# Feed-forward block of a hybrid layer: down projection after all gate and up pairs, in groups of four blocks with seven products

## The diff under test

All ten gate and up pairs of the chunks from the second on now run one after the other, without a down projection between them. VectorE leaves the hidden block (the product of the two) unsplit, and SyncE stores it in DRAM (`spill_f`). After the last up pair, the down projection of the first eight of these ten chunks is done in four groups of two chunks: four blocks of 128 hidden channels are read back (`load_f`), and 2 x 2 blocks (256 output channels, 512 hidden channels, 1056 tokens) are computed with seven products of half the former length, four output pairs for each group (`down_out`). VectorE makes the sums and low parts of the hidden blocks for a group (`down_sum`, `down_lo`), those of the next group during the second to fourth output pair of the group before, and adds the parts of every output pair into `hT` (`take_out`): four out of copies that ScalarE made of PSUM (`keep_out`), three straight from PSUM. The weights' sums and low parts are GpSimd's (`duo_low`). The last two chunks are read back too, and multiplied at the end as before.

```diff
-N_LOOP = (FCH - 3) // 2
+N_GU = FCH - 1
+N_PAIR = 2 * N_GU
+GROUPS = (N_GU - 2) // 2
+DUOS = 2 * GROUPS
+OUTS = 2 * DUOS
+FB_DOWN = PB_DOWN = 7 * N_PAIR
...
+        def pair_banks(p):
+            return (0, 2, 1) if p % 2 else (1, 3, 0)
+        def down_hi(g, j):
+            at = 14 * (g % 2) + 2 * j
+            return op_hi[:, at:at + 2, :]
+        def down_low(g, j, of_a, of_b):
+            if g % 2 == 0:
+                return of_a[:, 2 * j:2 * j + 2, :]
+            return of_a[:, 14 + 2 * j:16 + 2 * j, :] if j < 2 else of_b[:, 2 * j - 4:2 * j - 2, :]
+        def f_block(h, t):
+            return f_raw[:, 2 * h:2 * h + 2, t * HALF:(t + 1) * HALF]
...
+            def spill_f(c):
+                for q in (C11, C22, C12, C21):
+                    m, h = quarter(q)
+                    if q == C21:
+                        sp.wait_ge(c_taken, 8 * c + 4 + C21)
+                    else:
+                        sp.wait_ge(f_ready, 3 * c + q)
+                    sp.dma_start(f_dram[(2 * c + m) * P:(2 * c + m + 1) * P, h * HALF:(h + 1) * HALF],
+                                 at_quarter(gs, q)).then_inc(f_out, 16)
+            def load_f(g):
+                if g:
+                    sp.wait_ge(down_t, 4 * g)
+                    sp.wait_ge(down_lo_ready, 7 * (g - 1) + 3)
+                else:
+                    sp.wait_ge(tile_done, T_DOWN + 8)
+                sp.wait_ge(f_out, 64 * (2 * g + 2))
+                sp.dma_start(f_raw[:, :, :], f_dram[4 * g * P:4 * (g + 1) * P, :].rearrange("(k p) t -> p k t", p=P)).then_inc(
+                    f_in, 16)
...
-            def down(p, f, s0, d, n):
...
+                    product(j, (7 * p + i) % 4, (qb, qc, qb, qa, qb, qc, qb)[i], i in (0, 1, 3), fresh)
+            def down_out(o):
+                p, d, u, g = N_PAIR + o, o // 2, o % 2, o // 4
+                qa, qb, qc = pair_banks(p)
+                for i, j in enumerate((B11, T1, T2, B21, T3, B22, T4)):
+                    if i == 0:
+                        if o > 1:
+                            pe.wait_ge(down_added, 7 * (o - 2) + ADD_B)
+                        else:
+                            pe.wait_ge(c_taken, 4 * (p - 2) + C21)
+                    if i in (1, 3):
+                        if o:
+                            pe.wait_ge(down_added, 7 * (o - 1) + (ADD_A if i == 1 else ADD_C))
+                        else:
+                            pe.wait_ge(c_taken, 4 * (p - 1) + (C11 if i == 1 else C12))
+                    if i in (2, 4, 6):
+                        pe.wait_ge(copied, 4 * p + (S_COPY if i == 2 else U2_COPY if i == 4 else U3_COPY))
+                    if u == 0:
+                        pe.wait_ge(piece_lo, FB_DOWN + 7 * d + i + 1)
+                    if o % 4 == 0:
+                        pe.wait_ge(down_lo_ready, 7 * g + DOWN_LOWS.index(j) + 1)
+                    out = couple((qb, qc, qb, qa, qb, qc, qb)[i])
+                    wh, wl = duo_hi(7 * d + i), duo_low_at(d, i)
+                    xh, xl = down_hi(g, j), down_low(g, j, low_a, low_b)
+                    for k in range(2):
+                        cols = slice((2 * k + u) * P, (2 * k + u + 1) * P)
+                        for step, (w, x) in enumerate(((wh, xh), (wh, xl), (wl, xh))):
+                            for b in range(2):
+                                mm = pe.matmul(out[:, b, :], w[:, cols], x[:, k, b * HB:(b + 1) * HB],
+                                               start=(i in (0, 1, 3) and k == 0 and step == 0), stop=(k == 1 and step == 2),
+                                               skip_group_check=True)
+                    mm.then_inc(prod_done, 1)
...
-            for i in range(N_LOOP):
...
+            for p in range(N_PAIR):
+                pair(p, p == 0)
+            for o in range(OUTS):
+                down_out(o)
...
+            for o in range(OUTS):
+                g, d, u = o // 4, o // 2, o % 2
+                qa, qb, qc = pair_banks(N_PAIR + o)
+                if o == 0:
+                    act.wait_ge(f_ready, 3 * N_GU)
+                before = 7 * (o - 1)
+                more = g + 1 < GROUPS
+                keep_out(o, part_s, qb, 1, before + ADD_S if o else None)
+                if u and d + 1 < DUOS:
+                    duo_high(d + 1, 1)
+                if o == OUTS - 2:
+                    last_high(1, 0)
+                keep_out(o, part_5, qc, 2, before + ADD_5 if o else None)
+                if u and d + 1 < DUOS:
+                    duo_high(d + 1, 2)
+                elif o % 4 == 2 and more:
+                    down_high(g + 1, T1)
+                elif o == OUTS - 4:
+                    last_f_high(0)
+                elif o == OUTS - 2:
+                    last_high(1, 1)
+                keep_out(o, part_u, qb, 3, before + ADD_U2 if o else None)
+                if u and d + 1 < DUOS:
+                    duo_high(d + 1, 3)
+                    duo_high(d + 1, 4)
+                elif o % 4 == 2 and more:
+                    down_high(g + 1, T2)
+                elif o == OUTS - 4:
+                    last_f_high(1)
+                elif o == OUTS - 2:
+                    last_high(0, 0)
+                keep_out(o, part_g, qb, 5, before + ADD_U3 if o else None)
+                if u:
+                    if d + 1 < DUOS:
+                        duo_high(d + 1, 5)
+                        duo_high(d + 1, 6)
+                elif d + 1 < DUOS:
+                    duo_high(d + 1, 0)
+                if o % 4 == 1 and more:
+                    for j in (B11, B21, B22):
+                        down_high(g + 1, j)
+                if o % 4 == 2 and more:
+                    down_high(g + 1, T3)
+                    down_high(g + 1, T4)
+                if o == OUTS - 4:
+                    last_f_high(2)
+                    last_f_high(3)
+                if o == OUTS - 2:
+                    last_high(0, 1)
...
+            def duo_low(d):
+                st, s0, f = duo_st(d), 4 * (N_PAIR + d), FB_DOWN + 7 * d
+                a11, a12, a21, a22 = [raw_piece(st, m, h) for m in range(2) for h in range(2)]
+                s1, s2, s3 = [duo_raw(d, i) for i in (1, 2, 5)]
+                pool.wait_ge(pair_in[st], 32 * (N_GU + d // 2 + 1))
+                if d == 1:
+                    pool.wait_ge(f_out, 64 * N_GU)
+                pool.tensor_tensor(s1, a21, a22, ALU.add).then_inc(sums_ready, 1)
+                pool.wait_ge(sums_ready, s0 + 1)
+                pool.tensor_tensor(s2, s1, a11, ALU.subtract).then_inc(sums_ready, 1)
+                pool.tensor_tensor(a21, a11, a21, ALU.subtract).then_inc(sums_ready, 1)
+                pool.wait_ge(sums_ready, s0 + 2)
+                pool.tensor_tensor(s3, a12, s2, ALU.subtract).then_inc(sums_ready, 1)
+                pool.wait_ge(sums_ready, s0 + 4)
+                for i in range(7):
+                    pool.wait_ge(piece_hi, f + i + 1)
+                    raw = duo_raw(d, i)
+                    pool.tensor_tensor(duo_low_at(d, i), raw, duo_hi(7 * d + i), ALU.subtract).then_inc(piece_lo, 1)
+            for p in range(N_PAIR):
+                pair_low(p)
+            for d in range(DUOS):
+                duo_low(d)
...
+            def down_sum(g, j):
+                if g == 0:
+                    dve.wait_ge(prod_done, 7 * (N_PAIR - 1) + j // 2 + 1)
+                elif g > 1:
+                    dve.wait_ge(prod_done, duo_done(2 * g - 3, 1, 6))
+                else:
+                    dve.wait_ge(prod_done, PB_DOWN)
+                dve.wait_ge(f_in, 16 * (g + 1))
+                if j in (T2, T4):
+                    dve.wait_ge(down_t, 4 * g + {T2: 1, T4: 2}[j])
+                a, b = {T1: (f_block(0, 1), f_block(0, 0)), T2: (f_block(1, 1), down_low(g, T1, raw_a, raw_b)),
+                        T3: (f_block(1, 1), f_block(0, 1)), T4: (f_block(1, 0), down_low(g, T2, raw_a, raw_b))}[j]
+                tt_(down_low(g, j, raw_a, raw_b), a, b, SUB).then_inc(down_t, 1)
+            def down_lo(g, j):
+                dve.wait_ge(down_hi_ready, 7 * g + DOWN_LOWS.index(j) + 1)
+                if j in (T1, T2, T3, T4):
+                    dve.wait_ge(down_t, 4 * g + {T1: 2, T2: 4, T3: 3, T4: 4}[j])
+                    src = down_low(g, j, raw_a, raw_b)
+                else:
+                    src = {B11: f_block(0, 0), B21: f_block(1, 0), B22: f_block(1, 1)}[j]
+                tt_(down_low(g, j, low_a, low_b), src, down_hi(g, j), SUB).then_inc(down_lo_ready, 1)
+            def add_out(o, q, part, src, copies=None, products=None, after=None):
+                if copies is not None:
+                    dve.wait_ge(copied, 4 * (N_PAIR + o) + copies)
+                if products is not None:
+                    dve.wait_ge(prod_done, PB_DOWN + 7 * o + products)
+                if after is not None:
+                    dve.wait_ge(down_added, after)
+                out = down_at(o, q)
+                if part:
```

(249 more changed lines are left out.)

270 lines of the change are left out of this document (77 added, 193 removed).

## What the kernel has to compute

```python
n2 = rmsnorm(h, g_ffn[l])
h = h + (jax.nn.silu(n2 @ w_ffn_gate[l]) * (n2 @ w_ffn_up[l])) @ w_ffn_down[l]
...
y = rmsnorm(h, g_final)
```

## Where the time went without the edit

| | before |
|---|---|
| median of three runs, us | 1277.1 (1276.15 to 1277.25) |
| profiled execution, span, us | 1273.1 |
| TensorE matmul busy, us | 1242.9 (98%) |
| VectorE busy, us | 699.3 (55%) |
| ScalarE busy, us | 408.9 (32%) |
| GpSimd busy, us | 548.9 (43%) |
| mean granted TensorE clock | 0.994 |
| stretch 860 to 920 us: TensorE / VectorE / ScalarE / GpSimd busy, us of 60 | 60.0 / 26.7 / 19.2 / 35.1 |
| GpSimd, low part of a piece of weights, 128x512: one, ns | 1444 and 1363 |
| largest shares of the chain of waits | TensorE 85%, VectorE 10% |

### One profiled run, no edit

How to read it: one execution, slowest core, us unless ns; L and a number is a source line. 1 busy time by engine, 2 the same in 40 slices (tenths; PEclk the granted TensorE clock), 3 DMA queues, 4 the chain that set the end, 5 groups by cost and what they waited for, 6 DMA issues and landing times.

```text
span 1273.1 us, 20039 instructions
## 1 busy us (share of the span) xinstructions
PE 1242.9 (98%) x8606; PEld 1234.4 (97%) x8606; DVE 699.3 (55%) x853; ACT 408.9 (32%) x583; POOL 548.9 (43%) x335
## 2 busy tenths in 40 slices
PE   7999999999999999998999999999999999999997
PEld 7999999999999999998999999999999999999997
DVE  6795798828445632259944343434343434343545
ACT  5623311415122222225342324242424242424431
POOL 2312121211212244424874747474747474747731
PEclk9999999999999999999999999999999999999998
DMA  9369522154254431112111111112121212121203
GB/s 324 92 146 173 117 75 89 36 125 156 69 186 147 164 120 39 51 33 67 34 55 46 51 50 48 53 45 56 40 61 38 63 36 65 35 66 35 66 26 112
DMA packets 126289, 104.69 MB, mean 82 GB/s; under 512 B 9568, under 2 KB 112096, under 8 KB 126208
## 3 DMA queue, kind: packets, MB, share of 16 engines
q1 hardware_dynamic: 125056, 103.46, 28.2%
q10 hardware_dynamic: 1152, 0.06, 0.1%
HBM read 82.80 MB, written 17.43 MB: 79 GB/s over the span
## 4 chain that ended last, share of the span: by engine, by line
PE 85%; DVE 10%; issue 3%; ACT 1%; DMA 1%; POOL 1%; SPq 0%; DVEq 0%; ACTq 0%; POOLq 0%
PE psum L579 31%; PE psum L809 30%; PE psum L843 15%; PE psum L879 4%; DVE S L1438 2%; PE psum L599 1%; DVE sc_a L1438 1%; DVE low_b L1438 1%; DVE low_a L1438 1%; DVE gs L1438 1%; DVE sc_b L1438 1%; DMA xs<-in_x_turned 1%; POOL w_lo L1336 1%; PE psum L691 1%; PE psum L633 1%
## 5 line engine op out<-in xcount | busy, mean ns | idle before, releaser
L1336 POOL TENSOR_TENSOR w_lo<-stage,w_hi 128x1024 fp32r<-128x1024 f32 (+1 forms) x50 | 121.8, 2436 | 427.6 <-ACT w_hi L941 416.2
L809 PE MATMUL psum<-op_hi,w_hi 128*128 128x264 f32 x1064 | 216.8, 285 | 1.4 <-DVE gs L1942 1.4
L809 PE MATMUL psum<-op_hi,w_lo 128*128 128x264 f32 x1064 | 215.2, 283 | 0.0
L1438 DVE TENSOR_TENSOR hT<-psum,hT 128x1056 f32<-128x1056 f32 (+2 forms) x104 | 112.9, 1087 | 150.4 <-PE psum L843 80.8
L809 PEld LDWEIGHTS psum<-op_hi,w_hi 128*128 128x128 f32 x1064 | 164.7, 189 | 1.8 <-DVE gs L1942 1.6
L809 PEld LDWEIGHTS psum<-op_hi,w_lo 128*128 128x128 f32 x1064 | 165.2, 189 | 0.0
L579 PE MATMUL psum<-x_hi,w_hi 128*128 128x352 f32 x720 | 155.0, 324 | 1.1 <-DVE UP L1438 0.6
L579 PE MATMUL psum<-x_hi,w_lo 128*128 128x352 f32 x720 | 154.3, 323 | 0.0
L579 PE MATMUL psum<-x_lo,w_hi 128*128 128x352 f32 x720 | 154.2, 323 | 0.0
L809 PE MATMUL psum<-low_a,w_hi 128*128 128x264 f32 x684 | 139.0, 285 | 0.0
L579 PEld LDWEIGHTS psum<-x_hi,w_hi 128*128 128x128 f32 x720 | 121.5, 188 | 2.0 <-issue 1.0
(11 more groups left out here) (280 smaller groups left out, 2315.0 us busy)
## 6 DMA issues: line engine op xcount, KB each, us to landing
stage<-in_w_in SPq DMA_DIRECT2D x22, 512.0 KB, 4.7
stage<-in_w_ffn_up SPq DMA_DIRECT2D x14, 512.0 KB, 3.9
stage<-in_w_ffn_down SPq DMA_DIRECT2D x12, 512.0 KB, 3.8
pair_y<-in_w_ffn_gate SPq DMA_DIRECT2D x12, 512.0 KB, 4.7
stage<-in_w_ffn_gate SPq DMA_DIRECT2D x10, 512.0 KB, 3.8
pair_y<-in_w_ffn_down SPq DMA_DIRECT2D x10, 512.0 KB, 4.4
xs<-in_x_turned SPq DMA_DIRECT2D x8, 528.0 KB, 8.2
mp_scratch<-gate_t SPq DMA_DIRECT2D x8, 528.0 KB, 3.5
```

What stands on the lines that cost most here:

```text
L809: mm = pe.matmul(out[:, b, :], w[:, slot, k * P:(k + 1) * P], x[:, b * HB:(b + 1) * HB], start=(first and k == 0 and step == 0), stop=(k = ...
L1336: pool.tensor_tensor(to[:, slot, 0:cols], stage[:, slot, 0:cols], hi[:, slot, 0:cols], ALU.subtract).then_inc(lo_ready, 1)
L1438: return dve.tensor_tensor(out, a, b, op)
```

## On the chip

Run time went up by 1.9%.

The changed kernel takes 1299.9 us (median of four runs, 1298.6 to 1301.2); the kernel before took 1276.6 us beside it. Ratio 1.0189, 95% interval 1.0176 to 1.0202: slower by 1.9%. The profiled execution's span is 1299.4 us, against 1273.1 us before.

The account below looks back on a forecast made before the run. TensorE bounded the stretch before, and VectorE was expected to take the path over. From 1277 us, less 21 of TensorE's work, plus 18 of waits in groups and 8 at the change of phase: 1282 us, range 1263 to 1298.

Parts of the forecast that it names:

- The gain in TensorE's work: Down projections: eight old ones cost 184 us, 16 output pairs of seven half-length products 163 us, so 21 us less.
- The gate and up pairs: Gate and up products of the chunks: forecast to stay as they are, with no change in time.
- VectorE takes the path in the second to fourth output pair of a group: Down phase: added work falls mostly on VectorE and piles up in these pairs, where TensorE then waits for banks.
- The rival: Second and third group, work-ahead run: short products' chain holds TensorE whatever VectorE's load; 1296 us or more, no chance given.
- What that costs: Down phase: TensorE's waits for banks, 6 us in each of three groups, 18 us.
- The 47 us: VectorE's work per group of four output pairs: 8.4 + 17.6 + 20.9 us, against 40.8 us of TensorE.
- The last group: Last of the four groups of the down phase: the sum held no loss for it, only three groups losing 6 us.
- The change of phase: Start of down phase: first copy waits for VectorE's first 11 differences and last hidden-block quarters; about 8 us.
- The granted clock: TensorE's clock in the down phase: the prediction had no term; a later theory expected 5 to 9 us back from filled waits.
- The way to the other side: Down phase: VectorE meets GpSimd less, differences take 1.26 us, only some 6 us remain: 1262 us; faster given 0.32.

## Looking back

### Why the prediction had the direction right and the size wrong

**Main cause.** The new down phase takes 213.2 us where the old down projections took 184.8 us, because VectorE, not TensorE, sets its pace: a group of four output pairs takes 51.6 and 50.6 us in the middle of the phase, of which TensorE needs 40.9 us and VectorE works for 47.9 and 45.5. VectorE needs that long only because GpSimd works on weights beside it. With GpSimd idle in this phase the same VectorE operations took 31 us a group, the phase ended after 165.9 us, and the kernel took 1256.2 us, 1.6% less than before the change.

**The gain in TensorE's work, forecast at 21 us: right.** Sixteen output pairs of seven half-length products at the pace of the old pairs are 163.4 us, against 184.8 us, and the phase came to 165.9 us once GpSimd was idle. The gate and up pairs, forecast unchanged, took 409.8 us after 410.5.

**VectorE takes the path in the second to fourth output pair of a group: right.** With VectorE's work ahead for the third and fourth group left out, the waits in the two groups that do this work (15.8 us) vanished and the kernel fell to 1281.1 us. The rival, that products of half the length are too short for their chain of copies and banks, is out: TensorE ran there without a wait.

**What that costs, forecast at 18 us: too small, and this is the step that failed.** The prediction added up VectorE's operations of a group to 47 us, took off the 40.8 us of TensorE, and called the 6 us between them the loss of a group, in three groups. Against full pace the phase lost 10.4, 10.8 and 9.7 us from the third product of its first output pair to the fourth output pair of the first group, and from there to the same place of the next two: 31 us for 18. The 47 us themselves came out: VectorE was busy for 46.7 us in the mean of two periods. What was wrong was to take VectorE's work for the whole period. Its differences lie in three of the four output pairs, where TensorE waits for it; in the other, and at the start of the next, VectorE waits for TensorE's products and ScalarE's copies, 4.4 us in the mean. Work of 46.7 us and waits of 4.4 us make the period of 51.1 us. Whether the loss could fall to the 6 us is not shown: when matmuls filled TensorE's waits, VectorE's pauses shrank by 5.8 us over two periods, its operations took 4.4 us more, and the two periods were shorter by 1.3 us.

That the 47 us were met is in part luck. The prediction priced an addition between SBUF buffers at 1.1 us and a difference at 1.9 us, below the means of the rows of the kernel before from which it read them (1.24 us and (16.0 + 11.5) / 14 = 1.96 us). Measured in the two periods were 1.23 and 1.94 us, so these rows were a good guide; by durations a group is 49.4 us, and the overlap of rows, which the prediction did not count, takes 2.7 us off again. GpSimd was as busy where these rows were read, 76 of 100 us, as in the new phase, 160 of 213:

```profile
590.00:690.00 100.00, 97.40 (x727) 96.62 (x726) 70.14 (x55) 40.83 (x58) 76.26 (x45) 1.00 0.18 53
```

**The last group, forecast at nothing: 7.6 us.** VectorE has no next group there, but it has four differences for the last two chunks (2.07 us each), and TensorE waited 3.0 us for it. Behind that wait four products took 8.5 us in place of 5.8, at a granted clock of 0.66 in the mean.

**The change of phase, forecast at 8 us: 11.3 us.** The cause was as forecast: the first copy of the phase waits for VectorE to finish the last quarters of the hidden block, and VectorE had worked without a pause for 30 us by then. TensorE's wait of 2.8 us for the first low part of the new weights and two products at half pace lie inside these 11.3 us; without them the wait for the copy would have been longer.

**The granted clock was left out.** It fell to 0.93 in the phase (1.00 in the pairs), and the matmuls after the long waits ran at 1.2 GHz: busy time of 178.6 us for 163.4 us of work. Filling the waits of the first three groups with matmuls brought the clock from 0.97 to 1.00 in two stretches of 50 us, and the kernel took 1302.8 us, no less than without it; so in the groups this was no error of the sum. Behind the last wait, where four products took 2.7 us too long, it may have been one; that stays open.

**The way to the other side, forecast at 1262 us if VectorE met GpSimd less often: its condition did not come true, its time was near.** With GpSimd idle it was 1256.2 us.

The Trainium skill, "SBUF — State Buffer", section "Who interferes with whom", says that a VectorE instruction with two inputs in SBUF contends with a GpSimd instruction that reads SBUF, and that one with at most one such input does not, outside the modes with two ports. The traces agree: 0.70 us for an addition from PSUM with GpSimd busy or idle, and for those between SBUF buffers 1.30 us with GpSimd busy, against 0.70 us for 60 of 64 with GpSimd idle.

### What to carry to other kernels

When work is taken off a saturated engine, sum the work of every other engine per period of the new loop. Where a second engine comes out above the first, the gap between the two sums is the least that is lost: if its work is bunched in a part of the period, the engines wait for each other in turn, and its own waits come on top (46.7 us of work and 4.4 us of waits here, where the gap was 6 us). Before fewer products are bought with more additions, look where the additions' inputs lie: from PSUM one cost VectorE 0.70 us beside a busy GpSimd, from SBUF 1.30 us. And ask what the end waits for before a fall of TensorE's clock is called a loss: in the groups here it was VectorE, and the full clock did not shorten the kernel.

### What was not expected of the hardware

GpSimd's operations of 128x512 lengthened a VectorE operation with two SBUF inputs by up to 1.1 us, whichever its width: from 0.69 to 1.8 us at 528 elements, from 1.25 to 2.35 us at 1056. At the end of the phase, beside GpSimd's operations of 128x1024, additions of 528 elements took up to 2.9 us, that is up to 2.2 us more:

```profile
1215.75 2.90 DVE L1606 TENSOR_TENSOR hT<-hT,rstd_row 128x528 f32<-128x528 f32 x1
...
1219.19 2.27 DVE L1606 TENSOR_TENSOR hT<-hT,part 128x528 f32<-128x528 f32 x1
1215.21 5.69 POOL L1586 TENSOR_TENSOR wt_low<-wt_raw,wt_hi 128x1024 fp32r<-128x1024 f32 x2 [2.96 <-ACT wt_hi L1420]
```

It looks like one wait for each operation, as long as GpSimd's operation makes it, rather than a slower rate, so narrow operations of VectorE suffer most; that was read from the timelines and not tried by itself. GpSimd's low parts of 128x512 in `stage` lengthened as well, from 1.34 us in the pairs to 1.97 us in the down phase, though GpSimd's spans are rough.
